# A routed-expert stage: gate and up weights asked for as one 2 MB request a lane instead of two halves

## The chip, the cores and the metric

The kernel runs on one core of a Trainium2 chip. The metric is device time in microseconds (us), the median of several executions; one more execution was recorded by the hardware profiler, and all rows below come from it. The engines are named as in the profile: PE is TensorE (PEld its weight loads), DVE VectorE, ACT ScalarE, POOL GpSimd, SP SyncE, which computes nothing and issues DMA requests. The program's 16 DMA engines serve all queues.

## The reference, cut to what matters

One inference step of a decoder layer: 1024 prompt tokens and 8 sample tokens go through two kinds of attention and then a mixture of experts. Only the routed experts matter here. Each of the 1032 tokens picks 6 of 64 experts; an expert is a SwiGLU with a gate/up matrix of 1024 x 512 (2 MB in float32) and a down matrix of 256 x 1024 (1 MB). In the reference:

```python
def swiglu(x, w_gu, w_down):
    g, u = jnp.split(x @ w_gu, 2, axis=-1)
    return (jax.nn.silu(g) * u) @ w_down

yb = lax.map(lambda a: swiglu(a[0], w_e_gu[a[1]], w_e_down[a[1]]), (xb, block_expert))
y = jnp.zeros((N + 1, D), x.dtype).at[slot_token].add(yb.reshape(n_slots, D) * slot_gate[:, None])
```

The tokens are sorted by expert, each expert's rows are padded to whole tiles, and the results are added back with the gates.

## The kernel before, in words

The kernel is a chain of stages with a barrier between them: conditioning, input projections, attention, output projection and router, dispatch (which sorts tokens and also computes the shared expert), the routed experts (`stage_routed`, from L3061), and the combination. The change is in `stage_routed` alone.

The stage works on blocks of 128 rows, two blocks a step of its loop; such a step is called a pair here, and pairs are counted from 0 to 27. Block 0 (u = 0) of a pair has two lanes of 64 rows, block 1 (u = 1) four lanes of 32 rows: six lanes, each with one expert at a time and with its own buffer for gate/up weights (`WG[v]`, 2 MB; the names are `exWG` for lanes 0 to 3 and `WG` for 4 and 5) and for down weights (`WD[v]`, 1 MB). There is one buffer a lane, so new weights can be asked for only when the old ones are used up. A lane often keeps its expert in the next pair; then its request is issued with a false condition and moves nothing (`cond=`, `bounds_check`), but still counts up its semaphore.

In a pair PE runs, in this order (`pair`): the gate/up product of block 0, that of block 1 (L3176; each in two halves of four k steps, n = 0 and 1), then for each block a transpose of the activation (L3183), the transposes of the rows of the same block of the next pair (L3164) and the down product (L3194). A float32 product stands in the trace as two matmul records, so a gate/up product of block 0 is 32 records in 16 steps. ACT takes the sigmoid (L3223), DVE the two multiplications (L3266, L3269), ACT empties the down product and asks for the store of the result (512 KB a block). POOL asks for the gather of the rows of the block after next (L3126, 512 KB).

SP issues all weight requests in the order of the program (`weights`), and each wait holds up what is behind it. For a pair it first loads six expert numbers to registers. Then, for block 0 and then block 1 (u), it waits for PE's signal `s_gh` (the first half product of this block in the pair before is through), asks for the first half of each lane's gate/up weights (L3109, m = 0), waits for `s_gu` (the whole product is through) and asks for the second halves (m = 1). A half is 1 MB, rows of 8 KB to each of 128 partitions. Then the six down weights follow, each behind PE's signal `s_y` for its block (L3112) and behind the landing of the first down weights (L3113, used once); they are issued in L3114. PE waits for the landing of the first halves (`s_w`) ahead of the first half product and of the second halves (`s_wb`) ahead of the second half product (L3170). The first gate/up weights of the stage come in whole requests of 2 MB (L2732 and L3118), the first down weights in L3120.

Of the kernel before, what the change touches and what calls it, by code (L numbers as in the profile page):

```python
# [19 lines left out]
P = 128  # L20
# [14 lines left out]
NE, TK, NG, TKG, DE = 64, 6, 8, 4, 256  # L35
# [9 lines left out]
NL = N64 + N32  # L45
# [3 lines left out]
LANES = [[v for v in range(NL) if LANE_ROWS[v][0] == u] for u in range(2)]  # L49
# [96 lines left out]
def build(nc, T):  # L146
    root = ExitStack()
    with root:
# [30 lines left out]
        G["thr"] = sb("sthr", [P, NS // 2])  # L179
        G["gpos"], G["grow"] = sb("gpos", [P, 16]), sb("grow", [P, 16], I32)  # L180
        for st in (stage_ada, stage_in, stage_prompt, stage_out, stage_dispatch, stage_routed,
                   stage_combine):
            stage_name[0] = st.__name__[6:] + "_"
# [2878 lines left out]
def stage_routed(nc, T, G, sem, sb, ps):  # L3062


    c, pre = G["c"], "ex_"
    GU0, Y0, XT0 = 4, 7, 7
    WG = G["ex_WG"] + [sb(f"{pre}WG{i}", [P, KD, 2 * DE]) for i in range(4, NL)]
# [10 lines left out]
    s_ix, s_xt, s_xe, s_gu, s_sg, s_a1, s_a, s_at, s_ate, s_y, s_ye, s_k = (sem(pre + n) for n in names)  # L3078
    s_w, s_wd = ([sem(f"{pre}{n}{i}") for i in range(NL)] for n in ("w", "wd"))
# [1 line left out]
    s_st = [sem(f"{pre}st{i}") for i in range(2)]  # L3081
    s_z, s_wd0 = sem(pre + "z"), [sem(f"{pre}wd_first{i}") for i in range(NL)]
    s_wg0 = G["s_wg"] + [sem(f"{pre}wg_first{i}") for i in range(4, NL)]
    s_gh, s_wb = sem(pre + "gu_half"), [sem(f"{pre}w_low{i}") for i in range(NL)]
    half = lambda m: slice(4 * m, 4 * m + 4)
    every = lambda t, step, k: t[:, :].rearrange("p (r k) -> p k r", k=step)[:, k, :]
    out = T["yblk"]

    def run(eng, pair):

        used = eng.value_load(G["nblk"][0:1, 0:1], min_val=0, max_val=NQ)
        with eng.Fori(0, NQ // 2) as i:
            for q in range(2):
                with eng.If(i * 2 + q < used):
                    pair(i, q)

    with nc.Block() as block:
        @block.sync
        def _(sp):
            def weights(i, j):  # L3100
                load = [sp.value_load(G["loads"][0:1, bass.ds(i * 2 + (v * NQ + j), 1)], min_val=0, max_val=2 * NE - 1) for v in range(NL)]
                for u in range(2):
                    for m, (used, landed) in enumerate(((s_gh, s_w), (s_gu, s_wb))):
                        sp.wait_ge(used, i * 4 + (2 * j + u + 3))
                        for v in LANES[u]:
                            if m == 0:
                                sp.wait_ge(s_wg0[v], 16)
                            rows = T["w_e_gu"][0, bass.ds(load[v] % NE, 1)].rearrange("a (p k) n -> p (a k) n", p=P)
                            sp.dma_start(WG[v][:, half(m), :], rows[:, half(m), :],  # L3109
                                         cond=load[v] >= NE, bounds_check="skip_entire_dma").then_inc(landed[v], 16)  # L3110
                for v in range(NL):
                    sp.wait_ge(s_y, i * 8 + (4 * j + 2 * LANE_ROWS[v][0] + 5))  # L3112
                    sp.wait_ge(s_wd0[v], 16)  # L3113
                    sp.dma_start(WD[v][:, :, :], T["w_e_down"][0, bass.ds(load[v] % NE, 1)].rearrange("a (p k) n -> p (a k) n", p=P),  # L3114
                                 cond=load[v] >= NE, bounds_check="skip_entire_dma").then_inc(s_wd[v], 16)
            expert = [sp.value_load(G["loads"][0:1, v * NQ:v * NQ + 1], min_val=0, max_val=NE - 1) for v in range(NL)]
            for v in range(4, NL):
                sp.dma_start(WG[v][:, :, :], T["w_e_gu"][0, bass.ds(expert[v], 1)].rearrange("a (p k) n -> p (a k) n", p=P)).then_inc(s_wg0[v], 16)  # L3118
            for v in range(NL):
                sp.dma_start(WD[v][:, :, :], T["w_e_down"][0, bass.ds(expert[v], 1)].rearrange("a (p k) n -> p (a k) n", p=P)).then_inc(s_wd0[v], 16)  # L3120
            run(sp, weights)
# [18 lines left out]

        @block.tensor
        def _(pe):
            for s, start in ((s_xt, XT0), (s_gu, GU0), (s_gh, GU0), (s_at, 1), (s_y, Y0)):
                pe.sem_inc(s, start)

            def turn_first(u):
                pe.wait_ge(s_x[u], 16)
                for n in range(2):
                    pe.wait_ge(s_xe, 2 * u + n + 1)
                    for k in range(4):  # L3150
                        m = pe.transpose(pX[n][:, k * P:(k + 1) * P], every(X[u], KD, 4 * n + k), c("ident"))
                    m.then_inc(s_xt, 1)

            def pair(i, q):
                n0 = i * 4 + 2 * q

                def turn_next(u):

                    ahead = 2 * q + 2 + u
                    pe.wait_ge(s_x[u], i * 32 + (16 * q + 32))  # L3160
                    for n in range(2):
                        pe.wait_ge(s_xe, i * 8 + (2 * ahead + n + 1))
                        for k in range(4):
                            m = pe.transpose(pX[n][:, k * P:(k + 1) * P], every(X[u], KD, 4 * n + k), c("ident"))  # L3164
                        m.then_inc(s_xt, 1)

                def gate_up(u, n):

                    for v in LANES[u]:
                        pe.wait_ge((s_wb if n else s_w)[v], i * 32 + (q * 16 + 16))  # L3170
                    if n == 0:
                        pe.wait_ge(s_a, n0 + 1)
                    pe.wait_ge(s_xe, (n0 + u) * 2 + n + 1 + 2)
                    for k in range(4 * n, 4 * n + 4):
                        for v, r in PIECES[u]:
                            m = pe.matmul(pG[u][r, :], XT[u][:, k, r], WG[v][:, k, :], start=(k == 0), stop=(k == KD - 1))  # L3176
                    m.then_inc(s_gu if n else s_gh, 1)

                def turn_a(u):
                    pe.wait_ge(s_a, n0 + u + 1 + 1)  # L3180
                    pe.wait_ge(s_ate, n0 + u + 1)
                    for k in range(2):
                        m = pe.transpose(pA[:, k * P:(k + 1) * P], every(av[u], 2, k), c("ident"))  # L3183
                    m.then_inc(s_at, 1)

                def down(u, n):
                    if n == 0:
                        pe.wait_ge(s_ate, n0 + u + 1 + 1)
                        for v in LANES[u]:
                            pe.wait_ge(s_wd[v], i * 32 + (q * 16 + 16))  # L3190
                    pe.wait_ge(s_ye, (n0 + u) * 2 + n + 1)
                    for k in range(2):
                        for v, r in PIECES[u]:
                            m = pe.matmul(pY[n][r, :], AT[u][:, k, r], WD[v][:, k, n * 512:(n + 1) * 512], start=(k == 0), stop=(k == 1))  # L3194
                    m.then_inc(s_y, 1)

                for u in range(2):
                    for n in range(2):
                        gate_up(u, n)
                for u in range(2):  # L3200
                    turn_a(u)
                    turn_next(u)
                    for n in range(2):
                        down(u, n)

            for u in range(2):
                turn_first(u)
            run(pe, pair)
# [216 lines left out]
```

## Time and profile before

| | us |
|---|---|
| median of 3 runs | 2778.28 |
| lowest and highest run | 2778.24, 2780.05 |
| the profiled execution | 2777.61 |
| its span in the profile | 2775.6 |
| stage of the routed experts (first gate/up product to last down product) | 1968.65 to 2659.3 |

Times in rows count from the start of the span. A row of a timeline has its start, its length, the engine and line, the operation with output <- input and the number of records merged; in brackets stands how long the engine was idle before and what ended that. Records of one engine may overlap, as matmuls are pipelined. "DMA <tile>" as the one who ended a wait means that weights landed.

### The profile page before, as it was taken

How to read it: one execution, taken by the hardware profiler on the slowest of the kernel's cores; microseconds unless marked ns; L12 is line 12 of the kernel's file. 1: busy time of each engine (PE TensorE's matmuls, PEld its weight loads, DVE VectorE, ACT ScalarE, POOL GpSimd, SP SyncE). 2: the span in 40 equal slices, each digit the busy share in tenths (PEclk: the TensorE clock that was granted, in tenths of full speed). 3: DMA queues.
4: the chain of work that ended last, by engine and by line, in shares of the span. 5: the costliest groups of instructions: out<-in, count | busy, mean ns of one | idle time of the engine just before them, and what ended most of it. 6: DMA issues, size and time to landing. Idle time of an engine off the chain costs nothing. (4 is left out here: it accounts for less than half of the span.)

```text
span 2775.6 us, 46170 instructions
## 1 busy us (share of the span) xinstructions
PE 2454.4 (88%) x15358; PEld 1401.2 (50%) x15358; DVE 1500.3 (54%) x3817; ACT 1082.2 (39%) x2334; POOL 329.6 (12%) x389
## 2 busy tenths in 40 slices
PE   6998995879989899896888987999599999999957
PEld 2443442548878778784566654435233333333322
DVE  1556554658878878785888747378011111111146
ACT  1223212649978678784655531121011111111110
POOL 0000000111001010100132212101000000000025
PEclk9999997989999999997999998999799999999988
DMA  8123158722139021303201055423899989989857
GB/s 345 42 73 80 25 166 272 248 85 77 58 113 339 24 92 58 97 33 107 76 27 28 17 181 189 155 77 129 341 351 361 407 360 422 397 362 386 324 216 289
DMA packets 199114, 515.59 MB, mean 186 GB/s; under 512 B 24529, under 2 KB 108819, under 8 KB 167328
## 3 DMA queue, kind: packets, MB, share of 16 engines
q1 hardware_dynamic: 147332, 326.14, 32.3%
q0 software_dynamic: 27488, 122.89, 12.2%
q10 hardware_dynamic: 24132, 64.49, 6.0%
q8 instruction: 89, 1.46, 0.2%
q14 instruction: 73, 0.60, 0.1%
HBM read 761.99 MB, written 95.95 MB: 309 GB/s over the span
## 5 line engine op out<-in xcount | busy, mean ns | idle before, releaser
L3176 PE MATMUL routed_ex_pG<-dispatch_exWG,routed_ex_XT 128*64 128x512 f32 (+1 forms) x1792 | 401.4, 602 | 24.8 <-DMA dispatch_exWG<-in_w_e_gu 20.4
L2212 DVE TENSOR_REDUCE ssqc<-SQ 128x8 f32<-128x512 f32 x516 | 346.3, 683 | 109.9 <-ACT SQ L2015 95.9
L1923 PE MATMUL eK<-WA,LT 128*128 128x272 f32 x1032 | 326.9, 399 | 0.0
L1920 PE MATMUL eK<-dWkv,LT 128*128 128x256 f32 x1032 | 315.4, 388 | 11.8 <-ACT SQ L2015 11.3
L2015 ACT ACTIVATE SQ<-eK 128x512 f32<-128x512 f32 x516 | 291.9, 602 | 54.4 <-PE eK L1923 39.6
L3266 DVE TENSOR_TENSOR routed_ex_sg<-routed_ex_sg,routed_ex_pG 128x256 f32<-128x256 f32 x56 | 23.6, 422 | 483.3 <-ACT routed_ex_sg L3223 483.3
L3176 PEld LDWEIGHTS routed_ex_pG<-dispatch_exWG,routed_ex_XT 128*64 128x64 f32 (+1 forms) x1792 | 112.9, 125 | 305.8 <-issue 305.8
L1923 PEld LDWEIGHTS eK<-WA,LT 128*128 128x128 f32 x1032 | 200.2, 194 | 28.5 <-DVE numc L2211 0.2
L1920 PEld LDWEIGHTS eK<-dWkv,LT 128*128 128x128 f32 x1032 | 188.8, 194 | 47.2 <-ACT SQ L2015 16.5
L3194 PE MATMUL routed_ex_pY<-routed_ex_WD,routed_ex_AT 128*32 128x512 f32 (+1 forms) x1344 | 204.2, 596 | 0.5 <-DMA routed_ex_WD<-in_w_e_down 0.5
L3176 PE MATMUL routed_ex_pG<-routed_ex_WG,routed_ex_XT 128*32 128x512 f32 x896 | 200.2, 598 | 0.0
L3223 ACT ACTIVATE routed_ex_sg<-routed_ex_pG 128x256 f32<-128x256 f32 x56 | 21.6, 386 | 418.4 <-PE routed_ex_pG L3176 418.4
L1970 ACT ACTIVATE ujunk<-X,unb 128x384 bf16<-128x384 int16 (+5 forms) x192 | 169.4, 883 | 12.0 <-DVEq L2034 11.4
L635 PE MATMUL in_pp<-ada_Win,in_hT 128*128 128x512 f32 (+1 forms) x320 | 140.8, 597 | 9.8 <-ACT in_pr L533 9.8
L3234 ACT ACTIVATE routed_ex_Y<-routed_ex_pY 128x512 f32<-128x512 f32 x112 | 66.9, 597 | 192.9 <-PE routed_ex_pY L3194 188.3
L635 PE MATMUL in_pp<-ada_Win,ada_h 128*128 128x512 f32 (+1 forms) x320 | 140.6, 598 | 0.0
L2406 PE MATMUL out_oY<-X 128*128 128x512 f32 x256 | 116.9, 616 | 20.9 <-DVE z_out L2621 14.0
L3255 DVE COPY routed_ex_XT<-routed_ex_pX 128x512 f32<-128x512 f32 x116 | 74.7, 684 | 111.9 <-PE routed_ex_pX L3164 94.7
L1988 ACT ACTIVATE LT<-eT 128x512 f32<-128x512 f32 x168 | 98.2, 585 | 69.8 <-PE eT L1889 69.7
L1461 ACT ACTIVATE S<-S,mx 128x128 f32<-128x128 f32 (+7 forms) x128 | 98.4, 772 | 46.5 <-issue 25.8
L1444 ACT ACTIVATE PT<-aT 128x128 f32<-128x128 f32 (+3 forms) x160 | 68.5, 467 | 112.9 <-PE aT L1373 112.8
L3194 PEld LDWEIGHTS routed_ex_pY<-routed_ex_WD,routed_ex_AT 128*32 128x32 f32 (+1 forms) x1344 | 56.0, 118 | 105.5 <-issue 99.0
(624 smaller groups left out, 3875.4 us busy)
## 6 DMA issues: line engine op xcount, KB each, us to landing
dispatch_exWG<-in_w_e_gu SPq DMA_DIRECT2D x224, 1024.0 KB
routed_ex_WD<-in_w_e_down SPq DMA_DIRECT2D x174, 1024.0 KB, 23.6
routed_ex_WG<-in_w_e_gu SPq DMA_DIRECT2D x112, 1024.0 KB
s_yblk<-routed_ex_Y ACTq DMA_DIRECT2D x56, 512.0 KB
s_yblk<-zrows SPq DMA_DIRECT2D x21, 1024.0 KB
ada_Win<-in_w_ada ACTq DMA_DIRECT2D x8, 2048.0 KB
ada_Wada<-in_w_ada SPq DMA_DIRECT2D x8, 1024.0 KB, 12.4
dispatch_exWG<-in_w_e_gu SPq DMA_DIRECT2D x4, 2048.0 KB, 7.9
```

Source lines behind the costliest of these rows:

```text
L635: m = pe.matmul(pp[n % 2][0:R, 0:b - a], hT[t % 2][:, k, 0:R], Win[:, k, a:b], start=(k == 0), stop=(k == KD - 1))
L1461: m = act.activation(S[n % 2][a][:, 0:w], S[n % 2][a][:, 0:w], ACT.Exp, bias=mx[:, n % 2, a:a + 1], accum_out=sm[:, n % 2, a:a + 1])
L1920: pe.matmul(pK[kn % 3][:, 512 + z:512 + z + HK], key, Wkv[:, 4:8, 0:NOPE], start=True, stop=True)
L1923: pe.matmul(pK[kn % 3][:, z:z + HK + 16], key, WA[:, pr, :], start=True, stop=True).then_inc(s_KN, 1)
L1970: act.activation(ujunk[:, 0:w], hi16[:, a:a + w] if i < 16 else flat[:, a:a + w], ACT.Sign, bias=nb[:, j:j + 1], accum_out=cu[:, j:j + 1]) ...
L1988: act.activation(LT[u % 3][0:r, 0:cnt * P], pT[0:r, 0:cnt * P], ACT.Copy).then_inc(s_ev, 1)
L2015: act.activation(SQ[kn % 4].rearrange("p (a n) -> p a n", a=2), pK[kn % 3][:, :].rearrange("p (a n) -> p a n", a=2)[:, :, z:z + HK], ACT.S ...
L2212: dve.tensor_reduce(ssqc[cg % 2][:, n - 1 - tau, :], SQ[kn % 4].rearrange("p (h d) -> p h d", h=H), AX.X, ALU.add).then_inc(s_red, 1)
L2406: m = pe.matmul(pY[n][0:R, :], mT[t % 2][:, k, 0:R], Wo[:, k, n * 512:(n + 1) * 512], start=(k == 0), stop=(k == KD - 1))
L3176: m = pe.matmul(pG[u][r, :], XT[u][:, k, r], WG[v][:, k, :], start=(k == 0), stop=(k == KD - 1))
L3194: m = pe.matmul(pY[n][r, :], AT[u][:, k, r], WD[v][:, k, n * 512:(n + 1) * 512], start=(k == 0), stop=(k == 1))
L3255: dve.tensor_copy(XT[u][:, 4 * n:4 * n + 4, :], pX[n][:, :].rearrange("p (k r) -> p k r", k=4)).then_inc(s_xe, 1)
```

## The change

`s_gh` and `s_wb` go. SP waits once for `s_gu` per block and then asks for each lane's whole 2 MB, 16 KB to each partition. PE waits for all lanes of the block ahead of the first half product, and nothing ahead of the second; it signals only at the end of the whole product. The order of blocks, the down weights, the conditions and all buffers stay.

```diff
-    s_gh, s_wb = sem(pre + "gu_half"), [sem(f"{pre}w_low{i}") for i in range(NL)]
-    half = lambda m: slice(4 * m, 4 * m + 4)
@@ weights(i, j), on SP
                 for u in range(2):
-                    for m, (used, landed) in enumerate(((s_gh, s_w), (s_gu, s_wb))):
-                        sp.wait_ge(used, i * 4 + (2 * j + u + 3))
-                        for v in LANES[u]:
-                            if m == 0:
-                                sp.wait_ge(s_wg0[v], 16)
-                            rows = T["w_e_gu"][0, bass.ds(load[v] % NE, 1)].rearrange("a (p k) n -> p (a k) n", p=P)
-                            sp.dma_start(WG[v][:, half(m), :], rows[:, half(m), :],
-                                         cond=load[v] >= NE, bounds_check="skip_entire_dma").then_inc(landed[v], 16)
+                    sp.wait_ge(s_gu, i * 4 + (2 * j + u + 3))
+                    for v in LANES[u]:
+                        sp.wait_ge(s_wg0[v], 16)
+                        sp.dma_start(WG[v][:, :, :], T["w_e_gu"][0, bass.ds(load[v] % NE, 1)].rearrange("a (p k) n -> p (a k) n", p=P),
+                                     cond=load[v] >= NE, bounds_check="skip_entire_dma").then_inc(s_w[v], 16)
@@ start of PE's program
-            for s, start in ((s_xt, XT0), (s_gu, GU0), (s_gh, GU0), (s_at, 1), (s_y, Y0)):
+            for s, start in ((s_xt, XT0), (s_gu, GU0), (s_at, 1), (s_y, Y0)):
@@ gate_up(u, n), on PE
-                    for v in LANES[u]:
-                        pe.wait_ge((s_wb if n else s_w)[v], i * 32 + (q * 16 + 16))
                     if n == 0:
+                        for v in LANES[u]:
+                            pe.wait_ge(s_w[v], i * 32 + (q * 16 + 16))
                         pe.wait_ge(s_a, n0 + 1)
@@
-                    m.then_inc(s_gu if n else s_gh, 1)
+                    if n:
+                        m.then_inc(s_gu, 1)
```

## Rows read from the trace of the kernel before

**Rows 1.** The page: span, and busy time of the engines.
```profile
span 2775.6 us, 46170 instructions
...
PE 2454.4 (88%) x15358; PEld 1401.2 (50%) x15358; DVE 1500.3 (54%) x3817; ACT 1082.2 (39%) x2334; POOL 329.6 (12%) x389
```
**Rows 2.** Stretches: from:to, length, busy time (records) by engine, clock, DMA share, GB/s.
```profile
1968.00:2659.30 691.30, 674.92 (x4592) 242.15 (x4592) 116.83 (x224) 106.34 (x223) 61.76 (x108) 0.99 0.91 362
...
2054.90:2078.70 23.80, 23.80 (x168) 8.59 (x164) 4.17 (x8) 3.82 (x8) 2.29 (x4) 1.00 0.95 374
...
2012.90:2017.60 4.70, 3.73 (x34) 0.94 (x32) 0.84 (x2) 0.39 (x1) 0.00 (x0) 1.00 1.01 427
...
2181.70:2211.70 30.00, 26.92 (x195) 9.28 (x184) 5.01 (x10) 3.82 (x8) 2.29 (x4) 1.00 1.01 417
2235.00:2346.10 111.10, 111.10 (x780) 40.43 (x772) 20.41 (x39) 18.11 (x38) 11.44 (x20) 1.00 1.01 419
...
2427.00:2483.90 56.90, 56.30 (x406) 20.31 (x404) 10.52 (x21) 8.79 (x19) 4.76 (x9) 1.00 1.00 409
...
2205.00:2211.70 6.70, 3.64 (x32) 0.97 (x32) 0.84 (x2) 0.38 (x1) 0.00 (x0) 1.00 1.03 430
...
2355.10:2358.80 3.70, 3.64 (x32) 0.97 (x32) 0.84 (x2) 0.04 (x1) 0.00 (x0) 1.00 1.02 426
...
2474.70:2478.40 3.70, 3.64 (x32) 0.97 (x32) 0.84 (x2) 0.38 (x1) 0.00 (x0) 1.00 1.02 425
...
2212.60:2216.10 3.50, 3.50 (x22) 0.93 (x18) 0.00 (x0) 0.00 (x0) 0.00 (x0) 0.51 1.01 426
...
2004.20:2007.80 3.60, 3.60 (x10) 1.16 (x12) 0.00 (x0) 0.00 (x0) 0.00 (x0) 0.50 1.02 429
```
**Rows 3.** Waits, 1960 to 2660: engine, line, releaser, us in total, times, longest.
```profile
PE routed_ex_pG L3176 <- DMA dispatch_exWG<-in_w_e_gu: 20.4, 4, 9.6
...
PE routed_ex_pG L3176 <- DMA routed_ex_WG<-in_w_e_gu: 4.2, 2, 3.1
PE routed_ex_pY L3194 <- DMA routed_ex_WD<-in_w_e_down: 0.5, 1, 0.5
...
SPq L3114 <- PE routed_ex_pY L3194: 178.2, 52, 4.1
```
**Rows 4.** Timeline of PE in pairs 1, 8, 9, 15 and 25.
```profile
2004.17 9.44 PE L3176 MATMUL routed_ex_pG<-dispatch_exWG,routed_ex_XT 128*64 128x512 f32 x34 [9.12 <-DMA dispatch_exWG<-in_w_e_gu]
...
2174.06 7.64 PE L3176 MATMUL routed_ex_pG<-dispatch_exWG,routed_ex_XT 128*64 128x512 f32 x34
...
2211.79 0.62 PE L3176 MATMUL routed_ex_pG<-dispatch_exWG,routed_ex_XT 128*32 128x512 f32 x2 [3.11 <-DMA routed_ex_WG<-in_w_e_gu]
...
2350.99 3.65 PE L3176 MATMUL routed_ex_pG<-dispatch_exWG,routed_ex_XT 128*64 128x512 f32 x16 [1.22 <-DMA dispatch_exWG<-in_w_e_gu]
...
2587.70 7.64 PE L3176 MATMUL routed_ex_pG<-dispatch_exWG,routed_ex_XT 128*64 128x512 f32 x34
```
**Rows 5.** Timeline of SP's requests for pair 9 and for pair 25.
```profile
2181.75 4.16 SPq L3109 DMA_DIRECT2D dispatch_exWG<-in_w_e_gu  x6
...
2188.45 0.70 SPq L3109 DMA_DIRECT2D dispatch_exWG<-in_w_e_gu  x2
...
2578.25 0.69 SPq L3109 DMA_DIRECT2D dispatch_exWG<-in_w_e_gu  x2
```
**Rows 6.** Queues from 1946 to 1948: packets, MB, share of 16 engines' time.
```profile
q1 hardware_dynamic: 43, 0.70, 82.1%
q0 software_dynamic: 42, 0.17, 20.4%
```
**Rows 7.** The weights' queue from 1952 to 1953.8, requests of 2 MB.
```profile
q1 hardware_dynamic: 48, 0.79, 102.3%
```
**Rows 8.** The weights' queue from 1975 to 1985, requests of 1 MB.
```profile
q1 hardware_dynamic: 581, 4.24, 101.2%
```
**Rows 9.** The stores' queue from 2205 to 2211.7.
```profile
q10 hardware_dynamic: 207, 0.72, 26.2%
```

## The prediction

> **What bounds the kernel now.** I read the page first [rows 1]: TensorE is busy for 2454.4 of 2775.6 us. The change lies in the stage of the routed experts, so I take the table by stretches next, to see which resource sets the pace where [rows 2]. Over the whole stage PE works 674.9 of 691.3 us, the DMA engines 0.91 of it. In an ordinary pair of blocks (2054.9 to 2078.7) PE has no gap at all: 23.8 of 23.8 us. In the waits of the stage [rows 3] PE waits for gate/up weights only 24.6 us in all, in six events, and 0.5 us for down weights. Everything the change touches is in those few events and in whether it makes new ones.
>
> The timeline places them [rows 4]. Pair 1 starts after a wait of 9.12 us, and in its block 1 PE works only 3.73 of 4.70 us. Pair 9 waits 3.11 us between the halves of block 1, pair 15 waits 1.22 us between those of block 0; the 0.50 us for down weights are pair 20's. [rows 2] shows what limits them: in 2012.9 to 2017.6, 2181.7 to 2211.7, 2235.0 to 2346.1 and 2427.0 to 2483.9 the DMA engines' share is 1.00 or 1.01. There the queue is never empty, so the time when weights land is set by the bytes ahead of them, not by when they were asked for. The share of 0.91 over the stage says that elsewhere the queue runs dry between pairs.
>
> **The change, part by part.** (1) Less is asked early. SP asks for a block's first half when the first half product is through, for the second when the whole is, 3.5 us later. In the changed kernel the whole comes at the later time. For block 0 nothing moves: SP comes to it only after the down weights' waits, at 2181.75 [rows 5], when the product of block 0 has ended (pair 8 starts at 2174.06, sixteen steps take 7.64 - 0.60 = 7.03 us [rows 4], so 2181.1). The first halves of block 1 go out with the tail of that group, before 2185.9; in the changed kernel the whole goes out from 2188.45 on. Block 0's two lanes, 4 MB, keep the queue busy for 9.9 us (at 424 GB/s, 4.24 MB in 10 us [rows 8]), to 2192 at the least. Cost where the queue is full: 0. Where it is empty the weights land up to 3.5 us later. Pair 25 is the nearest to a cost: its request goes out at 2578.25 [rows 5]; at most two lanes' 4 MB take 10 us and the 1 MB of row fetches and stores beside them 2.5, so about 2591, and block 1 is due at 2587.70 + 7.03 = 2594.7 [rows 4]. Cost 0, with some 3 us to spare.
>
> (2) SP issues six requests fewer a pair. SP waits 178.2 us for PE in L3114 alone [rows 3], so it is not on the path: 0. PE executes two to four waits and one signal fewer per block; its steps already follow each other every 0.44 us with the boundary among them (7.03 / 16): 0, at most -1 us over 28 pairs.
>
> (3) The product waits for the whole. This is the cost. In the four loaded pairs the last landing of block 1 is what PE waits for or meets (the stretches 2012.9, 2205.0, 2355.1 and 2474.7 of [rows 2], pairs 1, 9, 15 and 20, each hold the first half product of block 1, 3.6 to 3.7 us, and the DMA engines at 1.01 to 1.03 beside it). Before, half a product (7.03 / 2 = 3.5 us) is left once that half lands. After, the whole product of 7.0 us is left. That is 3.5 us more per pair, wherever PE stood idle before it: 4 x 3.5 = 14.0 us. Pair 15's stall in block 0 (1.22) is swallowed by this, as block 1's landing decides.
>
> (4) What the larger request gives back. A half request moves in packets of 8 KB, a whole one, as the first loads show, in packets of 16 KB. One of 8 KB takes 1.012 x 160 / 517 = 0.313 us of an engine (4.24 MB are 517 packets) [rows 8], one of 16 KB 1.023 x 28.8 / 48 = 0.614 [rows 7], so 2 MB (8 packets an engine) go 0.1 us faster; over the full stretches ahead of pairs 15 and 20 this makes about 0.3 to 0.8 us. And the queues take turns packet by packet: 43 weight packets pass beside 42 of 4 KB [rows 6]. So while stores or row fetches wait, weights in 16 KB packets get 0.614 of 0.774 us in place of 0.313 of 0.473. Stores had 26.2% of the 6.7 us up to pair 9's landing [rows 9], 1.75 us or 11 packets of 0.16 us an engine; at 0.774 us a turn only 8.7 would pass: 0.4 us sooner. I take 0.3, 0.7, 0.8 and 0.9 us for pairs 1, 9, 15 and 20: -2.7. Pair 20's 0.50 us for down weights vanishes behind the longer product: -0.5. Bounds of this term: 0, and 5.1 us a pair, if all 512 small packets of a pair (2 MB of fetches and stores, 32 an engine at 0.16 us) fell behind the weights.
>
> The Trainium skill, DMA: Bandwidth & Descriptors (Bandwidth), has 1 MB taking 6.15 us and 16 MB 79.0 us and advises large transfers. By that an estimate is 1.3 us saved for each request that is merged, some 5 us before pair 9's landing. The trace does not bear it out: 1 MB requests one behind the other already move 4.24 MB in 10 us [rows 8].
>
> (5) The clock. After PE's gap of 3.11 us before 2211.79 the granted clock was 0.51 from 2212.6 to 2216.1 [rows 2], which is the 1.2 GHz level, and cost 3.5 / 2 = 1.75 us. Pair 1's start ran at 0.50 too (2004.2), after its 9.12 us; after pair 15's 1.22 us it was 1.00 (2355.1). Pairs 1 and 9 keep such a fall. Pair 15's block 0 is due at 2346.1 (2350.99 less the wait of 1.22, the half product of 3.5 and its last step's tail), its last weights landed by 2350.9, 0.7 sooner by step (4), so PE stands idle to about 2350.2, longer than in pair 9, and I expect a new fall: block 0 ends at 2359.0 and not 2357.2, against block 1's landing near 2358.0 (2358.8 less 0.8): +0.9. Bounds: 0, and 3 x 1.75 = 5.2 if pairs 1 and 20 have one more each.
>
> Sum: 14.0 - 2.7 - 0.5 + 0.9 = 11.7 us. The profiled execution took 2777.61 us (span 2775.6), the median is 2778.28; 2778.28 + 11.7 = **2790.0 us**, 0.42% slower.
>
> **Rivals.** *More waits and falls* (2794 to 2800): pairs close to their landing inside the full stretch 2235 to 2346, where PE never waits now (111.1 of 111.1 us), begin to wait, and the clock falls again in pairs 1 and 20. For it: no row gives their spare time. Against it: there the landing is the queue's, so a wait that appears early in the stretch is taken off pair 15's. With two falls more and 1.5 us of waits: 2790.0 + 3.5 + 1.5 = 2795.
>
> *The queue gives most of it back* (2779 to 2783.8): weights passing fetches and stores land 2 to 3 us sooner in all four pairs; 4 x (3.5 - 2.5) + 0.9 - 0.5 = 4.4, so 2782.7. For it: the turn-taking of [rows 6]. Against it: the stores of pair 9 have begun long before its landing, so most pass anyway. Here too belongs that the change does little of what it says, since block 0's halves are already asked for together: then only the wait in PE is left, which is term (3).
>
> *Faster* (2772): the same mechanism past its turning point. If the block 1 weights of the four pairs land more than 3.5 us sooner, PE's longer product is outrun; at the bound of 5.1 us it makes 4 x (3.5 - 5.1) = -6.4: 2771.9. It needs every small packet of the pair to be still unserved then; in 2205.0 to 2211.7 store packets were moving at full turn. By the Trainium skill's table (above) it would also come out here.
>
> **How the numbers follow.** This kernel's measurement can tell about 0.2%, 5.6 us. Forecast 0.63 (2785 to 2794), more waits 0.19, given back 0.13, faster 0.05. Eight in ten: 2782.5 to 2797. Faster than 2772.7: 0.05; within: 0.13; slower than 2783.8: 0.82. The range takes in the lower part of 'more waits' and the upper part of 'given back'.
>
> **What would show it.** Right: in pairs 9 and 20 block 1 starts its product in one go after the landing, PE's idle time for gate/up weights grows from 24.6 to about 35 us, still in pairs 1, 9, 15 and 20; pairs elsewhere stay at 23.8 us; the landings of pair 9 stay within 1 us of now, counted from the pair's start; packets of 16 KB at about 0.61 us. Step (1) is wrong if pairs 4, 8 or 25 begin to wait. Step (4) is wrong if landings come over 2 us sooner. Step (5) is wrong if no clock fall follows 2346. The forecast fails if ordinary pairs change their 23.8 us, or if the loaded pairs lengthen by much less than 3 us.

## The result

| | before | after |
|---|---|---|
| median, same chip | 2778.57 us (4 runs, 2778.24 to 2780.05) | 2801.14 us (4 runs, 2799.72 to 2808.5) |
| ratio, 95% interval | | 1.0088 [1.0073, 1.0102] |
| profiled execution | 2777.61 us | 2800.29 us |
| its span | 2775.6 us | 2798.4 us |
| its stage of the routed experts | 690.6 us | 708.8 us |

The change makes the kernel 22.6 us slower. The forecast was 2790.0 us, 11.7 slower; its range ended at 2797.0. Of the 22.8 us by which the two spans differ, 18.2 lie in the stage, 1.1 ahead of it and 3.5 behind it (2678.5 to 2798.4 is 119.9 us, before 116.3).

The page of after, its first part, answers to [rows 1]. PE's busy time grew by 10.7 us, but 6.8 of it lie ahead of the stage, where the change does nothing; the rows below show how much belongs to the stage.

```profile
span 2798.4 us, 45581 instructions
PE 2465.1 (88%) x15358; PEld 1407.9 (50%) x15358; DVE 1498.5 (54%) x3817; ACT 1082.4 (39%) x2334; POOL 333.7 (12%) x389
```

Then the stretches of after, in the columns of [rows 2]: the stage; pair 4, an ordinary one; the two full stretches ahead of pair 15 and ahead of pair 20; the new clock falls in pairs 9, 15 and just ahead of pair 20.

```profile
1969.70:2678.50 708.80, 678.13 (x4592) 243.60 (x4592) 116.83 (x224) 106.31 (x223) 61.77 (x108) 0.98 0.88 353
...
2081.70:2105.50 23.80, 23.80 (x168) 8.58 (x164) 4.17 (x8) 3.82 (x8) 2.29 (x4) 1.00 0.94 344
...
2236.00:2358.00 122.00, 117.41 (x812) 42.37 (x808) 20.87 (x40) 19.08 (x40) 11.44 (x20) 1.00 0.97 404
2447.00:2483.00 36.00, 32.48 (x224) 11.80 (x222) 6.85 (x13) 6.48 (x13) 4.57 (x8) 0.98 0.99 408
...
2212.20:2219.00 6.80, 3.46 (x20) 0.85 (x24) 0.00 (x0) 0.00 (x0) 0.00 (x0) 0.50 0.99 417
2358.90:2362.40 3.50, 3.50 (x10) 1.01 (x8) 0.00 (x0) 0.00 (x0) 0.00 (x0) 0.51 0.98 413
2481.80:2488.70 6.90, 5.13 (x12) 1.51 (x14) 0.00 (x0) 0.00 (x0) 0.00 (x0) 0.51 1.02 430
```

An ordinary pair is as long as before, 23.8 us without a gap. PE's busy time in the stage is 678.1 of 708.8 us where it was 674.9 of 690.6: 3.2 us of the growth is slower work, 15 us is standing still. And the DMA engines' share over the stage went down, from 0.91 to 0.88, with the same bytes to move.

The waits of PE from 1960 to 2690, in the columns of [rows 3]:

```profile
PE routed_ex_pG L3171 <- DMA dispatch_exWG<-in_w_e_gu: 31.8, 6, 10.8
PE routed_ex_pG L3171 <- DMA routed_ex_WG<-in_w_e_gu: 6.9, 2, 6.3
```

Together 38.7 us against 24.6, in eight events. One of them, 9.9 us, is the start of the stage; the timeline of PE in after places the rest, in pairs 1, 9 (twice), 15, 20, 22 and 26:

```profile
2006.16 9.37 PE L3171 MATMUL routed_ex_pG<-dispatch_exWG,routed_ex_XT 128*64 128x512 f32 x32 [10.81 <-DMA dispatch_exWG<-in_w_e_gu]
...
2202.18 7.09 PE L3171 MATMUL routed_ex_pG<-dispatch_exWG,routed_ex_XT 128*64 128x512 f32 x32 [1.21 <-DMA dispatch_exWG<-in_w_e_gu]
2215.54 1.07 PE L3171 MATMUL routed_ex_pG<-dispatch_exWG,routed_ex_XT 128*32 128x512 f32 x2 [6.27 <-DMA routed_ex_WG<-in_w_e_gu]
2358.54 9.34 PE L3171 MATMUL routed_ex_pG<-dispatch_exWG,routed_ex_XT 128*64 128x512 f32 x34 [4.86 <-DMA dispatch_exWG<-in_w_e_gu]
2483.57 10.15 PE L3171 MATMUL routed_ex_pG<-dispatch_exWG,routed_ex_XT 128*64 128x512 f32 x34 [4.09 <-DMA dispatch_exWG<-in_w_e_gu]
...
2541.43 0.62 PE L3171 MATMUL routed_ex_pG<-dispatch_exWG,routed_ex_XT 128*32 128x512 f32 x2 [0.60 <-DMA routed_ex_WG<-in_w_e_gu]
...
2630.71 7.64 PE L3171 MATMUL routed_ex_pG<-dispatch_exWG,routed_ex_XT 128*64 128x512 f32 x34 [0.90 <-DMA dispatch_exWG<-in_w_e_gu]
```

A wait shows in the pair whose product follows it, while the length of a pair, from start to start of block 0's product, holds the wait at its end. So the 1.21 us ahead of pair 9 lengthen pair 8, and the 4.86 us ahead of pair 15 lengthen pair 14. Four pairs of after as stretches, 8, 9, 14 and 15; an undisturbed one takes 23.84 us:

```profile
2177.05:2202.18 25.13, 23.92 (x169) 8.62 (x165) 4.17 (x8) 4.42 (x9) 2.29 (x4) 1.00 1.01 421
2202.18:2234.05 31.87, 25.60 (x164) 8.86 (x164) 4.17 (x8) 3.21 (x7) 2.29 (x4) 0.89 0.78 315
2329.43:2358.54 29.11, 23.98 (x168) 8.68 (x165) 4.17 (x8) 4.41 (x9) 2.29 (x4) 1.00 1.01 418
2358.54:2384.07 25.53, 25.53 (x164) 9.09 (x164) 4.17 (x8) 3.22 (x7) 2.29 (x4) 0.93 1.00 417
```

Worked out from the same starts in the traces of the kernels below, the pairs that take more than an ordinary one (23.8 to 23.9 us) are these. This table is what the experiments are read by.

| pair | before | after | late request | wait for the whole | both, 1 MB | block 0 only | block 1 only | loads by block | and first waits on PE |
|---|---|---|---|---|---|---|---|---|---|
| 0 | 35.5 | 36.5 | 33.9 | 35.9 | 37.5 | 36.7 | 33.8 | 33.3 | 27.0 |
| 1 | 26.9 | 27.8 | 26.9 | 27.7 | 26.7 | 25.3 | 31.9 | 28.3 | 29.6 |
| 8 | | 25.1 | | 24.1 | 25.2 | | | | |
| 9 | 29.0 | 31.9 | 30.1 | 33.9 | 31.9 | 27.2 | 34.2 | 25.9 | 27.8 |
| 12 | | | | 25.0 | 26.2 | | | | |
| 14 | | 29.1 | | 26.9 | 29.1 | 28.2 | 24.0 | | |
| 15 | 26.2 | 25.5 | 28.1 | 26.8 | 25.5 | 26.2 | 29.1 | 24.0 | 24.0 |
| 19 | | 28.0 | | 26.7 | 29.1 | 25.9 | | | |
| 20 | 24.8 | 26.3 | 27.6 | 25.5 | 25.5 | 25.5 | 30.0 | 24.1 | 24.6 |
| 22 | | 24.5 | | | 27.6 | | 24.5 | | |
| 25 | | 24.8 | | | 25.7 | | | | |
| stage | 690.6 | 708.8 | 694.8 | 705.4 | 715.2 | 695.9 | 708.2 | 683.9 | 681.2 |

The change costs pairs 8, 14, 19, 22 and 25 time too, which were ordinary before (14 and 19 hold the waits ahead of 15 and 20). The prediction had named pairs 8 and 25 as the sign against its first step. The view of SP shows how such a delay begins. Before, its requests for pair 8, made in pair 7, a stretch of 3 us at the end of them, and the whole of pair 7:

```profile
2157.28 4.79 SPq L3109 DMA_DIRECT2D dispatch_exWG<-in_w_e_gu  x6
2162.45 0.80 SPq L3109 DMA_DIRECT2D routed_ex_WG<-in_w_e_gu  x2
2164.61 0.71 SPq L3109 DMA_DIRECT2D dispatch_exWG<-in_w_e_gu  x2
...
2163.00:2166.00 3.00, 3.00 (x28) 1.53 (x18) 1.16 (x3) 0.77 (x2) 0.16 (x1) 1.00 1.02 427
2150.23:2174.06 23.83, 23.83 (x168) 8.60 (x164) 4.17 (x8) 3.82 (x8) 2.29 (x4) 1.00 1.01 414
```

And after, where pair 7 starts 2.98 us later by the clock of the span:

```profile
2160.68 7.80 SPq L3104 DMA_DIRECT2D dispatch_exWG<-in_w_e_gu  x4
2168.86 0.80 SPq L3104 DMA_DIRECT2D routed_ex_WG<-in_w_e_gu  x2
...
2167.00:2169.00 2.00, 2.00 (x16) 1.42 (x14) 1.19 (x3) 0.77 (x2) 0.18 (x1) 1.00 0.41 172
2153.21:2177.05 23.84, 23.84 (x168) 8.61 (x164) 4.17 (x8) 3.82 (x8) 2.29 (x4) 1.00 0.94 379
```

Before, block 1's first halves go out close behind block 0's and the queue has no hole (share 1.02, 427 GB/s). After, the 7.80 us of the first row hold SP's wait for the whole product. Block 1's requests come at their end, the last two at 2168.86, and from 2167 to 2169 the DMA engines are at 0.41. Over pair 7 their share falls from 1.01 to 0.94; 0.07 of 23.84 us is 1.7 us of transfers not made (2.0 us by the bytes, 379 against 414 GB/s). They are made later, and everything behind them in the queue is later too. Pair 9 then waits at its start; the experiments show that this wait needs the longer wait of PE as well.

### The profile page after: what moved, and what is told of

The parts are those of the page before. It is cut to its first block and busy times, and to the rows that moved or that the text cites. A ratio compares the mean times of both kernels' runs of the same rounds, so it can differ in the third digit from the quotient of the medians.

```text
span 2798.4 us, 45581 instructions
## 1 busy us (share of the span) xinstructions
PE 2465.1 (88%) x15358; PEld 1407.9 (50%) x15358; DVE 1498.5 (54%) x3817; ACT 1082.4 (39%) x2334; POOL 333.7 (12%) x389
## 5 line engine op out<-in xcount | busy, mean ns | idle before, releaser
L1920 PE MATMUL eK<-dWkv,LT 128*128 128x256 f32 x1032 | 314.5, 387 | 12.3 <-ACT SQ L2015 11.8
L1923 PEld LDWEIGHTS eK<-WA,LT 128*128 128x128 f32 x1032 | 199.4, 193 | 28.2 <-DVE numc L2211 0.2
L2406 PE MATMUL out_oY<-X 128*128 128x512 f32 x256 | 117.1, 617 | 20.4 <-DVE z_out L2621 13.5
## 6 DMA issues: line engine op xcount, KB each, us to landing
ada_Wada<-in_w_ada SPq DMA_DIRECT2D x8, 1024.0 KB, 12.3
```

Source lines behind the costliest of these rows:

```text
L1920: pe.matmul(pK[kn % 3][:, 512 + z:512 + z + HK], key, Wkv[:, 4:8, 0:NOPE], start=True, stop=True)
L1923: pe.matmul(pK[kn % 3][:, z:z + HK + 16], key, WA[:, pr, :], start=True, stop=True).then_inc(s_KN, 1)
L2406: m = pe.matmul(pY[n][0:R, :], mT[t % 2][:, k, 0:R], Wo[:, k, n * 512:(n + 1) * 512], start=(k == 0), stop=(k == KD - 1))
```

## The experiments

Theories, as the expectations name them in their own words: the wait for the whole product's weights sets the loss; against it, the later request does; the larger request gives some back. The kernels of the first four runs share one chip, the next four another, the last four a third; the kernel before ran beside them each time (medians 2778.11, 2780.61 and 2781.48 us). "Stage" is always the profiled execution's, from the first gate/up product to the last down product.

**The changed kernel again.** No edit.

> The changed kernel again, beside the kernel before on the same chip, and for its time outside the stage of the routed experts. Every theory expects 2800 to 2802 us. If the 3.6 us that the first profile shows after the stage (in the combination) belong to the change, they are there again; if they are chance of the clock, the combination lasts 105 to 110 us without a pattern.

2801.97 us, 1.0073 [1.0053, 1.0094], stage 709.2. The stage agrees with the first execution within 0.4 us. The part behind the stage is long again, 122.4 us.

**The late request alone.** Halves of 1 MB as before, both asked for behind the whole product; PE waits by halves.

```diff
-for m, (used, landed) in enumerate(((s_gh, s_w), (s_gu, s_wb))):
+for m, (used, landed) in enumerate(((s_gu, s_w), (s_gu, s_wb))):
```

> The kernel before with one thing changed: both halves are asked for when the whole product is through; PE still waits half by half, requests stay at 1 MB. Theory A (the product waits for the whole, as forecast; late requests cost nothing because the queue is full): 2778 to 2780 us. Theory B (the late request of block 1 leaves the queue empty for 2 to 3 us in most pairs, and in loaded stretches that time is never made up, so later landings come later): 2784 to 2790 us, and waits in pairs 9, 15, 20 grow by 2 us or more. Theory C (the larger packets are the harm): 2778 us.

2784.99 us, 1.0021 [1.0008, 1.0034]. In the stage:

```profile
1974.50:2669.40 694.90, 675.57 (x4592) 242.34 (x4592) 116.81 (x224) 106.46 (x223) 62.04 (x108) 0.99 0.90 360
```

4.2 us more than before in the stage, 6.9 in the median, and the interval of the ratio lies above 1. Asking later is not free, though small by itself: it falls on pairs 9, 15 and 20, which wait anyway and grow by 1.2, 1.9 and 2.8 us, while pair 0 happens to be 1.6 us shorter. Pairs 8, 22 and 25 stay ordinary. The hole of pair 7 is there with halves of 1 MB as well:

```profile
2154.49:2178.32 23.83, 23.83 (x168) 8.60 (x165) 4.17 (x8) 3.82 (x8) 2.30 (x4) 1.00 0.90 366
```

This kernel is a little later than the change itself. SP has twelve requests to issue where the change has six, so the second halves follow the first, in this pair from 2171.23 on, 16.7 us after its start:

```profile
2161.96 7.80 SPq L3109 DMA_DIRECT2D dispatch_exWG<-in_w_e_gu  x6
2170.14 0.80 SPq L3109 DMA_DIRECT2D routed_ex_WG<-in_w_e_gu  x2
2171.23 0.71 SPq L3109 DMA_DIRECT2D dispatch_exWG<-in_w_e_gu  x2
```

In after everything is asked for by then (2168.86 + 0.80 is 16.4 us after the pair's start). The median time of the last gate/up request of a pair is 15.7 us after its start in before, 16.1 in after and 17.9 here.

Pairs 7, 18, 21 and 24 lie ahead of the loaded ones 8 and 9, 19 and 20, 22, and 25. The DMA engines' share in each, read as in this row from the stretch of that pair:

| pair | before | late request | after | block 0 only | loads by block |
|---|---|---|---|---|---|
| 7 | 1.01 | 0.90 | 0.94 | 1.01 | 0.97 |
| 18 | 0.97 | 0.88 | 0.90 | 0.94 | 0.97 |
| 21 | 0.78 | 0.72 | 0.70 | 0.78 | 0.84 |
| 24 | 0.81 | 0.72 | 0.73 | 0.80 | 0.82 |

Wherever block 1's request is late, 0.06 to 0.11 of a pair is missing ahead of the loads; where it is not, next to nothing is.

**The wait for the whole alone.** Requests as before; PE waits for both halves of all lanes ahead of the first half product.

```diff
-for v in LANES[u]:
-    pe.wait_ge((s_wb if n else s_w)[v], i * 32 + (q * 16 + 16))
 if n == 0:
+    for v in LANES[u]:
+        pe.wait_ge(s_w[v], i * 32 + (q * 16 + 16))
+        pe.wait_ge(s_wb[v], i * 32 + (q * 16 + 16))
```

> The kernel before with one thing changed: PE waits for both halves of all lanes ahead of the first half product; requests go out as before, early and at 1 MB. Theory A: 3.5 us in each of pairs 1, 9, 15 and 20, with a clock fall more: 2789 to 2794 us. Theory B: the same mechanism is real but only half of the change's cost, 2787 to 2793 us, and pairs 8, 22 and 25 stay at 23.8 us. Theory C: 2778 to 2781 us.

2794.80 us, 1.0053 [1.0036, 1.0071]. The stage, and PE's longest wait behind its first two pairs, in pair 9:

```profile
1974.50:2679.90 705.40, 679.60 (x4592) 243.69 (x4592) 116.83 (x224) 106.45 (x223) 62.04 (x108) 0.97 0.89 354
...
2219.20 1.07 PE L3177 MATMUL routed_ex_pG<-dispatch_exWG,routed_ex_XT 128*32 128x512 f32 x2 [6.99 <-DMA routed_ex_WG<-in_w_e_gu]
```

14.8 us more in the stage. The records behind the wait take 1.07 us in place of 0.62: the clock is at its lower level. Pairs 22 and 25 stay ordinary and pair 8 grows by 0.25 us alone, so this wait by itself does not make their waits in after.

**Both, with requests of 1 MB.** The two edits above together. The changed kernel differs from it by the size of the requests, and with it by their number and by the time at which the second half of a lane is asked for.

> Both edits of the two runs before together: halves of 1 MB, both asked for late, and PE waits for the whole. It differs from the changed kernel by the size of the requests and packets alone. Theory A and B: 2800 to 2804 us, so the size is worth 0 to 3 us at most, in favour of the larger. Theory C (16 KB packets or 2 MB requests are the harm): clearly below the changed kernel, under 2795 us.

2807.08 us, 1.0097 [1.0077, 1.0117].

```profile
1971.10:2686.30 715.20, 677.87 (x4592) 243.80 (x4592) 116.81 (x224) 106.28 (x223) 61.76 (x108) 0.98 0.88 349
```

24.6 us more than before, where the parts alone make 4.2 + 14.8 = 19.0. The late request costs 4.2 us where PE waits by halves, and 9.8 (715.2 - 705.4) where it waits for the whole, since then more pairs have nothing to spare. The large request gives back 715.2 - 709.2 = 6.0 us, or 6.4 against the first execution of after. The pair table shows where: in pairs 12, 22 and 25 (2.3, 3.1 and 0.9 us), while pairs 0 and 1, 8 and 9, 14 and 15, 19 and 20 together take the same within 0.3 us. The medians on this chip tell the same: 16.7 us more than before for the wait, 12.3 for the late request on top, 5.1 given back.

**The kernel before again**, for the spread.

> The kernel before, unchanged, for the spread of its profile and of the times outside the stage of the routed experts. Every theory: 2773 to 2787 us, as its runs on this chip; the stage at 690 to 692 us from first gate/up product to last down product. If the part after the stage lasts 116 to 120 us here too, the 1 to 6 us by which other kernels are longer there are chance.

2782.95 us, 1.0008 [0.9993, 1.0023]; stage 688.1, 2.5 us under the first execution, from pair 0 (32.3 us in place of 35.5). The stage's start at 1978.2 is 9.6 us later than there. So what lies ahead of the stage moves by up to 10 us from execution to execution, and a difference of 2.5 us in a stage means nothing.

**The change for block 1 alone, and for block 0 alone.** In each kernel one block of a pair asks for 2 MB behind `s_gu` and waits once, the other stays as before.

```diff
 for u in range(2):
+    if u == 1:              # in the other kernel: u == 0
+        sp.wait_ge(s_gu, i * 4 + (2 * j + u + 3))
+        for v in LANES[u]:
+            sp.wait_ge(s_wg0[v], 16)
+            sp.dma_start(WG[v][:, :, :], ..., cond=load[v] >= NE, ...).then_inc(s_w[v], 16)
+        continue
@@ on PE
-for v in LANES[u]:
+for v in (LANES[u] if n == 0 or u != 1 else []):
```

> The change made for block 1 alone; block 0 keeps its halves. Theory B (the late request counts, and it is late for block 1 alone, since SP reaches block 0's requests after its product anyway): the stage takes 702 to 706 us (11 to 15 more than before), pair 9 loses most, pairs 8, 22 and 25 wait as in the changed kernel. Theory A (the wait in PE alone): 698 to 702 us, and pairs 8, 22 and 25 stay at 23.8 us.

2803.61 us, 1.008 [1.0061, 1.0099].

> The change made for block 0 alone; block 1 keeps its halves and its early request. Theories A and B alike: only the wait in PE is left, so the stage takes 694 to 698 us, with the loss in pairs 15 and 20 (they wait 4 to 5 and 2 to 3 us for block 0) and none in pairs 8, 22 and 25. If requests for block 0 were late as well, pairs 3, 7 and 18 (two lanes of block 0) would land over 2 us later after their request's old time.

2789.97 us, 1.0035 [1.0023, 1.0047]. The stages, block 1 alone first, then block 0 alone:

```profile
1975.50:2683.80 708.30, 680.49 (x4592) 243.92 (x4592) 116.81 (x224) 106.40 (x223) 62.05 (x108) 0.98 0.88 353
```
```profile
1972.10:2668.10 696.00, 676.54 (x4592) 243.13 (x4592) 116.83 (x224) 106.41 (x223) 62.05 (x108) 0.98 0.90 359
```

Block 1's part costs 17.6 us of the stage, nearly the whole loss and more than the 11 to 15 expected, and block 0's 5.3. They are not a sum, as both meet around pairs 15 and 20: pairs 14, 15, 19 and 20 together take 8.4 us more with block 1 alone, 7.3 with block 0 alone and 10.4 with both. With block 0 alone pairs 8, 22 and 25 are ordinary, and the DMA engines' shares of the table above are those of before, within 0.03. So the holes come from block 1's request, which moves, and not from block 0's, which hardly does (in pair 11 from 7.0 to 7.5 us after the pair's start).

One expectation failed here: with block 1 alone pairs 8, 22 and 25 were to wait as in the changed kernel, and only pair 22 does. Pairs 8 and 25 end with a wait for block 0's weights. It shows in full only where block 1's request is late and PE also waits for the whole of block 0, that is in the changed kernel, also on top of other edits, and in the kernel with both edits in 1 MB.

**Asking sooner.** If the time of a request is what counts, requests made sooner than before must gain. Before, SP loads all six expert numbers of a pair and then asks; here it loads the numbers of a block just ahead of that block's requests. Nothing else is changed.

```diff
-load = [sp.value_load(...) for v in range(NL)]
+load = {}
 for u in range(2):
+    for v in LANES[u]:
+        load[v] = sp.value_load(...)
```

> The kernel before with one edit that asks for block 0's weights sooner: SP loads the expert numbers of a block's lanes just before that block's requests, in place of all six ahead of the first request. Block 0's first request should go out 2 to 3 us sooner. Theory B (the queue's empty time at a pair's start is lost for the loaded pairs): the waits of pairs 9, 15 and 20 shrink by up to 2 us each, the stage takes 684 to 688 us, the whole 2772 to 2776 us. Theory A (the queue is full there, request times do not matter): no change, 690 to 691 us.

2773.37 us, 0.9979 [0.9966, 0.9993]. The stage, and the requests for pair 9, which answer to [rows 5]:

```profile
1970.40:2654.30 683.90, 672.90 (x4592) 241.92 (x4592) 116.80 (x224) 106.41 (x223) 62.04 (x108) 0.99 0.92 367
...
2180.41 7.05 SPq L3111 DMA_DIRECT2D dispatch_exWG<-in_w_e_gu  x6
```

6.7 us less in the stage. The first request comes 5.3 us after pair 8's start (2175.07 in this trace), where it came 7.7 after it (2181.75 less 2174.06 [rows 4]). Pairs 9, 15 and 20 become 3.1, 2.1 and 0.7 us shorter, although every request has its old size: that the queue is full over a stretch, as [rows 2] show, does not make the time of the requests ahead of it indifferent.

**With almost no stores.** The kernel with both edits in 1 MB, and the changed kernel, each with the store of a block's result cut from 128 rows to one, and with the zeros that fill the rest of the output written ahead of the stage: these two leave most of the routed experts' result out.

```diff
-act.dma_start(out...rearrange("a p d -> p (a d)"), Y[u][:, :])
+act.dma_start(out...rearrange("a p d -> p (a d)")[0:1, :], Y[u][0:1, :])
```

> e3_late_and_wait (halves of 1 MB, both late, PE waits for the whole) with the stores of the stage cut from 128 rows to 1 row a block; the buffer of results is filled with zeros in an earlier stage, so the results of the routed experts are left out but for one row in 128, and the stages before it take longer. Only the stage of the routed experts is read. It has 1 MB less to move in a pair, 2.5 us of the DMA engines: every theory expects 700 to 708 us in place of 715.2. It is the partner of the next kernel.

2784.12 us, 1.0013 [1.0, 1.0026], stage 690.9. That is 24.3 us less than with the stores, where every theory expected 7 to 15: the stores cost this stage more than was thought.

> The changed kernel with the same cut of its stores and the same filling. With full stores the larger requests save 715.2 - 709.0 = 6.2 us of the stage. Theory T (weights gain because queues take turns by packet, and a 16 KB packet passes fewer stores and row fetches): with the stores gone only the row fetches are left to be passed, so the gain falls to 1 to 3 us. Theory R (larger requests or packets are faster by themselves, about 0.3 us for each request merged or more): the gain stays at 5 to 7 us.

2777.15 us, 0.9989 [0.9976, 1.0001], stage 687.8.

In the stage the large request is worth 3.1 us here and 6.0 with the stores; in the medians it is worth 7.0 here and 5.1 with them (2807.08 - 2801.97). The two measures point opposite ways, by no more than single stages and these intervals can tell, and so the runs don't show that stores are where the large request gains. A rival stands beside it: with 2 MB requests the second half of block 1's weights is asked for 1.7 us sooner than with two requests of 1 MB behind the same signal (the last request at 16.1 against 17.9 us). No run has the large packets without the sooner request.

That the queues take turns packet by packet shows in the counts, in the queues' rows of the kernel with both edits in 1 MB (2004 to 2007) and of after (2002 to 2008), q1 being the weights and q10 the stores, while both have work:

```profile
q1 hardware_dynamic: 118, 0.87, 68.5%
q10 hardware_dynamic: 112, 0.42, 34.0%
```
```profile
q1 hardware_dynamic: 142, 2.06, 80.8%
q10 hardware_dynamic: 143, 0.52, 21.2%
```

One packet against one in both. The weights' share goes from 68.5 to 80.8%, as the working of step (4) has it (0.313 of 0.473 is 66%, 0.614 of 0.774 is 79%). The Trainium skill, DMA: Bandwidth & Descriptors (Queues, rings and completion order), states it as a rule: a DMA engine goes round the queues that have work and changes only at the end of a packet. The trace agrees with it, with 118 packets beside 112 and 142 beside 143.

**The first waits out of SP's way.** SP also waits, once a lane, for the first weights of the stage to land before it overwrites them. Here PE, which reads them, waits in its place, on top of the edit that asks sooner.

```diff
-sp.wait_ge(s_wg0[v], 16)
-sp.wait_ge(s_wd0[v], 16)
@@ on PE, ahead of the block's first product and of its down product
+pe.wait_ge(s_wg0[v], 16)
+pe.wait_ge(s_wd0[v], 16)
```

> e7_loads_by_block with a further edit: PE, and not SP, waits for the landing of the stage's first weights, so that SP can ask for pair 1's weights while the first down weights still land. Theory B (the time of a request counts, also at the start): pair 1's requests go out at about 1980 and not 1994, its wait of 9 us falls to 2 us or less, the stage takes 674 to 679 us, the whole 2764 to 2770 us. Theory A: pair 1's weights are bound by the bytes ahead of them, 683 us and 2773 us as before this edit.

2771.39 us, 0.9961 [0.9945, 0.9977]: 10.1 us under the kernel before and the fastest of all kernels here. The stage and SP's first request for pair 1, which came at 1993.98 before:

```profile
1970.80:2652.00 681.20, 673.88 (x4592) 242.03 (x4592) 116.76 (x224) 106.34 (x223) 61.76 (x108) 0.99 0.92 369
...
1981.31 5.37 SPq L3109 DMA_DIRECT2D dispatch_exWG<-in_w_e_gu  x6
```

Pair 0 goes from 35.5 to 27.0 us, as its end no longer holds the wait for pair 1's weights; pair 1 takes 2.7 us of it back. The gain is smaller than expected (674 to 679 us of the stage). Against the kernel with the first edit alone, pair 0 gains 6.3 us and pairs 1 and 9 lose 3.1, and the stage's 683.9 - 681.2 = 2.7 us is no more than one stage differs from execution to execution. So the two edits together are shown to gain, and the second by itself is not.

**The change on top of these two edits.**

> The same two edits on the changed kernel: does one request of 2 MB stay the slower form when SP asks sooner? Theory B: yes. Block 0's request now can be sooner than the end of the product, and here it is late as well; the distance to the kernel of the run before is at least the 18 us of the stage that the change cost on the old base: 2783 to 2790 us. If the loaded pairs were slow only because SP came late, the distance would shrink to under 10 us: below 2778 us.

2796.38 us, 1.0051 [1.0035, 1.0067].

```profile
1976.50:2681.70 705.20, 677.65 (x4592) 243.33 (x4592) 116.73 (x224) 106.38 (x223) 62.01 (x108) 0.98 0.89 356
```

24.0 us of the stage more than the kernel just above, where the change alone cost 18.2, and above the 2783 to 2790 us expected. A better fed queue does not shelter from the change. It has more to lose by it, as here block 0's request becomes late too: in pair 11 it goes out 4.2 us after the pair's start in the kernel just above and 7.5 in this one.

## Why the prediction was wrong

The direction was right, the places were right in the main, and the size was half of it. One chain of differences splits the stage by the prediction's steps; each number is a stage less the one before it:

| | stage | difference | predicted |
|---|---|---|---|
| before | 690.6 | | |
| + wait for the whole: steps (3), (5) | 705.4 | +14.8 | 14.0 - 0.5 + 0.9 = +14.4 |
| + late request: step (1) | 715.2 | +9.8 | 0 |
| + large request: step (4) | 708.8 | -6.4 | -2.7 |
| sum | | +18.2 | +11.7 |

In another order the late request costs 4.2 and the wait 20.4; in each order the two make 24.6. The split between the last two rows hangs on the kernel between them, which asks for its second halves later than the change does; without it, all that the change does beside the wait, steps (1), (2) and (4), is 708.8 - 705.4 = +3.4 us, and was to be -2.7. The other 4.6 us of the spans are outside the stage.

**Step (1) failed.** It set the late request to 0 where the queue is full, and to 0 elsewhere with 3 us to spare. It took the fullness of the queue as given, and it isn't: in before, pair 7 was full only because block 1's first halves came just in time, and the change opens the hole itself. It also asked only whether the late block would itself be landed in time. That held for its example, as block 1 of pair 25 does not wait in after; but all that follows in the queue is late as well, and PE waits 0.90 us ahead of pair 26 and 1.21 us ahead of pair 9, both times for block 0's weights, whose request had hardly been moved. These two waits take both parts of the change: with the late request alone, or with block 1 changed alone, they are not there, and the wait for the whole alone gives 0.25 us ahead of pair 9. That it is the time of the requests is shown from both sides: later alone cost 4.2 us, sooner alone gained 6.7, and with only block 0 changed, where the time hardly moves, there is neither hole nor wait in pairs 8, 22 and 25.

**Step (2)** can't be told apart in these runs. The ordinary pair is still 23.80 us in 23.80 and starts 23.84 us behind the one before it, so PE gained nothing from its fewer waits. That SP has six requests fewer to issue may be part of what is booked under step (4).

**Step (3) had the mechanism right**, and its sum came out, 14.8 measured against 14.4 with its companions, but that so near is in part luck. In the kernel with the wait alone the first loaded place (pairs 0 and 1) took 1.1 us more, pairs 8 and 9 5.1, pairs 14 and 15 3.8, pairs 19 and 20 3.6, and pair 12, which no step named, 1.2. The step also had block 1's landing decide everywhere. In fact block 0 of pairs 15 and 20 now waits for its second half, at the end of pairs 14 and 19, and what is waited there is taken off the wait in pairs 15 and 20.

**Step (4)** had the right sign and the wrong place. Its -2.7 was booked in pairs 1, 9, 15 and 20; there nothing was gained, and the 6.0 to 6.4 us of the stage (5.1 in the median) lie in pairs 12, 22 and 25. Its mechanism, packets of 16 KB in turn with packets of 4 KB, is in the trace; that it is where the gain comes from isn't shown, as the large request also brings the second halves forward. Landings over 2 us sooner in four pairs would have been 8 us or more, which it isn't.

**Step (5)** was right about pair 15: after the wait of 4.86 us the clock is 0.51 from 2358.9 to 2362.4. It had one new fall; after has one ahead of and in pair 20 as well (2481.8). Pair 9's lasts 6.8 us where it was 3.5, but PE works in only 3.46 of them, so it costs no more. Its price of 0.9 (its own figures, 2359.0 less 2358.0, give 1.0) took block 1's landing to hide half of the fall in pair 15. The landing no longer decided there, so the fall cost its 1.7 us in full. The 3.2 us by which PE's busy time in the stage grew are 18% of the loss there.

PE's idle time for gate and up weights was to be 35 us and was 38.7.

Of the rivals, *more waits and falls* came nearest, and its price, 2795, was too low as well. It looked for the new waits inside the full stretch 2235 to 2346; pair 12, which lies there, does grow in the kernels with 1 MB requests that wait for the whole (25.0 and 26.2 us), but hardly in the changed kernel (23.88 and, in its second execution, 24.17). The waits that it missed, in pairs 22 and 25, and most of pair 8's, appear only where block 1's request is late. *The queue gives most of it back* and *faster* had the large request's gain as their mechanism; that gain was 6 us in all and not 10 to 20, and not in the four pairs.

The Trainium skill, Perfetto Trace Analysis (DMA Optimizations), says that splitting DMAs may let some of them start sooner and so finish the whole sooner if the DMA engines are generally idle. The measured case is the change read backwards: two halves in place of one request are 18.2 us of the stage faster. Most of that, 14.8 us, is PE starting on the first half; the other 3.4 us are what the sooner request brings less what the small requests cost. Here it pays although the engines are 0.91 busy over the stage: what the halves fill are the holes at block 1's requests, which a mean of 0.91 doesn't show.

**Left open.** The part ahead of the stage and the part behind it took 4.6 us more in the profiled execution of after. Over all profiled executions the stage starts between 1968.6 and 1978.2 and the part behind it takes 115.6 to 122.4 us. The kernel before has both the earliest start and the latest, and the two lowest values behind the stage belong to the change on top of two edits (115.6) and to the kernel before (116.0), the two highest to the changed kernel (119.9, 122.4). Nothing in those parts is touched by the change, and no run tells whether they follow from it. How much of the large request's gain is turn-taking, and how much the sooner second halves, is open too.

## What to carry to other kernels

Where one buffer is refilled behind its last use, ask for the free part at once, in pieces, even into a queue that a stretch of the profile shows full: look for the spare time at the last place where the queue ran empty or nearly so ahead of the stall, not at the stall. A wait that is moved from half a block to a whole one costs about the half block's work where the data comes last (3.5 us by the sum, 1.1 to 5.1 measured in four places), and this can be estimated from one profile before it is built. The engine that issues the requests deserves its own timeline: register loads and one-time waits ahead of its requests cost 10 us here, although the page shows no work of its own on SP.

## What the runs showed of the hardware

Going from 8 KB to 16 KB packets raised the weights' share against 4 KB store packets from 68.5 to 80.8%, without a change in the order or the number of queues. The granted clock's falls to its lower level (0.50 to 0.51, 1.2 GHz) are not decided by the length of one wait: in after PE's waits of 4.09, 4.86 and 6.27 us each brought one and that of 1.21 us none, before a wait of 3.11 us brought one, and in the kernel with the late request alone one of 3.51 us, in block 0 of pair 20, brought none (the clock is 1.00 behind it):

```profile
2482.08 4.21 PE L3176 MATMUL routed_ex_pG<-dispatch_exWG,routed_ex_XT 128*64 128x512 f32 x18 [3.51 <-DMA dispatch_exWG<-in_w_e_gu]
```

In the kernel with block 0 alone a wait of 1.99 us brought one (0.50 from 2476.1 to 2479.5) and one of 3.01 us in pair 9 none. A fall costs half of PE's busy time in it; two product records that take 0.62 us together take 1.07 there.
